# Input tiles and half slabs queued in order of use, constants held back, and the first norm's bias rows loaded before the residual tiles

### What is the reference?

```python
def trunk(x, ...):
    for i in range(DEPTH):                       # DEPTH = 2
        if i % N_MIXERS == 0:
            h, s = gla_mixer(x, ...)             # q, k, v, r and a low-rank gate from x @ w_in
        else:
            h, s = conv_mixer(x, ...)
        x = layer_norm(ALPHA * x + h, ln1_g[i], ln1_b[i])
        x = layer_norm(ALPHA * x + mlp(x, mlp_w_up[i], mlp_w_down[i]), ln2_g[i], ln2_b[i])
    return x, ...

def gla_mixer(x, s0, w_in, w_gate_up, b_gate, norm_g, w_o):
    proj = x @ w_in
    q, k, v, r, gl = jnp.split(proj, [...], axis=-1)
    log_a = jax.nn.log_sigmoid(gl @ w_gate_up + b_gate) / GLA_TAU
    o, s = gla_core(q, k, v, log_a, s0)
    o = o * lax.rsqrt(jnp.mean(jnp.square(o), axis=-1, keepdims=True) + RMS_EPS) * norm_g
    return (o * jax.nn.silu(r)) @ w_o, s
```

### Which lines change?

Four things change place; no arithmetic is changed.

- POOL: half slab 0 goes before tile i=1, the tiles i=1 to 4 follow, then half slab 1, glw and rst. Slabs 2 and 3, which went out together at i=2, go out one at a time at i=6 and i=10, each ahead of the tile of that step.
- SP: only the identity and the parameters go at once. `rowA` waits for half slab 0, `w_g4` and the masks for half slab 1.
- PE, DVE, ACT: the first five tiles are multiplied by half 0 first and then by half 1. The transposes run two tiles ahead at the start; those of i=5 stand before the product of i=4. The two gl products move behind i=5.
- SP, before the first norm: `rowB` is loaded before the residual tiles, after a wait for `gate(15)`, instead of at t=8.

```diff
@@ sync_program
             e.dma_start(out=ident[:], in_=cst_d[:, C_ID:C_ID + 128]).then_inc(*inc("c_id", by=16))
+            e.dma_start(out=prm[:], in_=prm_d[:, :]).then_inc(*inc("c_prm", by=16))
+            q.wait_ge(*at("slab", 0))
+            e.dma_start(out=rowA[:], in_=rows_d[0]).then_inc(*inc("c_row", by=16))
+            q.wait_ge(*at("slab", 1))
             e.dma_start(out=rowB[:, 0:512], in_=w_g4[:, :]).then_inc(*inc("c_wg", by=16))
-            e.dma_start(out=prm[:], in_=prm_d[:, :]).then_inc(*inc("c_prm", by=16))
-            e.dma_start(out=rowA[:], in_=rows_d[0]).then_inc(*inc("c_row", by=16))
             e.dma_start(out=mask[:], in_=cst_d[:, C_MASK:C_MASK + 256]).then_inc(*inc("c_mask", by=16))
...
+            q.wait_ge(*at("gate", NSTEP - 1))
+            e.dma_start(out=rowB[:], in_=rows_d[2]).then_inc(*inc("rows", 0, 1, by=16))
             for t in range(NT):
...
                     q.wait_ge(*at("gate_x", NSTEP - 1))
-                    e.dma_start(out=rowB[:], in_=rows_d[2]).then_inc(*inc("rows", 0, 1, by=16))
@@ pool_program
             x_load(0)
+            load(1)
             x_load(1)
-            load(1)
             x_load(2)
+            x_load(3)
+            x_load(4)
             load(2)
             e.dma_start(out=glw[:], in_=w_gl.rearrange("(k p) n -> p k n", p=128)).then_inc(*inc("glw", by=16))
-            x_load(3)
             e.dma_start(out=rst[:], in_=cst_d[:, C_RST:C_RST + 576]).then_inc(*inc("rst", by=16))
...
-                if i == 2:
-                    load(4)
-                if i + 4 < NT:
+                if i in (6, 10):
+                    load(3 + (i == 10))
+                if i + 4 < NT and i:
                     x_load(i + 4)
@@ tensor_program
-            for i in range(3):
-                x_transpose(i)
-                if i == 2:
+            x_transpose(0)
+            x_transpose(1)
+            for i in range(5):
+                if i:
+                    q.wait_ge(*at("xT_in", i - 1))
+                else:
                     q.wait_ge(*at("xTs"))
-                    r_product(0, 0)
-            x_transpose(3)
-            q.wait_ge(*at("xT_in", 0))
-            r_product(1, 0)
-            q.wait_ge(*at("xT_in", 1))
-            r_product(2, 0)
-            for i in range(3):
+                r_product(i, 0)
+                if i < 4:
+                    x_transpose(i + 2)
+            for i in range(5):
                 r_product(i, 1)
-            q.wait_ge(*at("glw"))
-            gl_product(4)
-            for i in range(3, NT):
+            for i in range(5, NT):
...
-                if i in (4, 8, 12):
+                if i in (5, 8, 12):
+                    if i == 5:
+                        q.wait_ge(*at("glw"))
+                        gl_product(4)
                     gl_product(i // 4 - 1)
```

More of the change, by code:

```diff
@@ L855, in vector_program @@
             x_evac_d(3)
-            for i in range(3):
+            x_evac_d(5)
+            for i in range(5):
                 rg_half(i)
-            gl_evac(4)
-            for i in range(3, NT):
+            for i in range(5, NT):
                 if i % 2 == 0 and i + 1 < NT:
@@ L862, in vector_program @@
                 rg_half(i)
-                if i in (4, 8, 12):
+                if i in (5, 8, 12):
+                    if i == 5:
+                        gl_evac(4)
                     gl_evac(i // 4 - 1)
@@ L1222, in scalar_program @@
             x_evac_a(0)
-            x_evac_a(2)
             for a in range(2):
-                for i in range(2):
+                for i in range(5):
+                    if a == 0 and i in (0, 2):
+                        x_evac_a(i + 2)
                     silu(i, a)
-            silu(2, 0)
-            silu(2, 1)
-            for i in range(3, NT):
+            for i in range(5, NT):
                 if (i + 1) % 2 == 0 and i + 1 < NT:
```

### What does the profiler show before the change?

One profiled execution on the slowest core, in us unless ns is written; L12 is line 12 of the kernel. 1 busy time (PEld: TensorE's weight loads), 2 busy tenths in 40 slices (PEclk: granted clock), 3 DMA queues, 4 the chain that ended last, 5 costly groups with the idle time before them and its releaser, 6 DMA issues.

```text
span 1635.4 us, 24979 instructions; the slowest of 8 cores (1627.9 to 1635.4 us)
## 1 busy us (share of the span) xinstructions
PE 1563.8 (96%) x8736; PEld 817.3 (50%) x8736; DVE 867.8 (53%) x1293; ACT 574.3 (35%) x1302; POOL 187.2 (11%) x217
## 2 busy tenths in 40 slices
PE   3899999986999999999999999999999999999997
PEld 1345555553554454454555555555554554544543
DVE  1236677665943343343349856569733433433469
ACT  1255665643741030130136622236620220310344
POOL 3341111001210000000012311002200000000000
PEclk9899999998999999999999999999999999999998
DMA  8834442366043113303303444330411330330214
GB/s 119 96 60 102 81 111 76 80 150 189 1 81 53 21 32 53 52 1 53 52 8 32 64 41 40 52 56 1 78 25 29 52 52 1 52 53 4 48 56 158
DMA packets 105519, 96.56 MB, mean 59 GB/s; under 512 B 37426, under 2 KB 97714, under 8 KB 105396
## 3 DMA queue, kind: packets, MB, share of 16 engines
q0 software_dynamic: 80528, 54.88, 24.8%
q1 hardware_dynamic: 24868, 40.08, 7.6%
HBM read 132.11 MB, written 17.70 MB: 92 GB/s over the span
## 4 chain that ended last, share of the span: by engine, by line
PE 89%; DMA 3%; DVE 3%; issue 2%; ACT 2%; POOL 1%; DVEq 0%; ACTq 0%; SPq 0%; POOLq 0%
PE pb L424 42%; PE pb L692 33%; PE pb L528 4%; PE pb L473 3%; DMA xin_s<-xp 3%; PE pb L707 1%; PE pb L635 1%; ACT sqo_s L1392 1%; DVE xr_s L1142 1%; PE pb L454 1%; DVE S_s L948 1%; PE pb L644 1%; PE pb L588 1%; PE pb L586 1%; DVE H_s L873 1%
## 5 line engine op out<-in xcount | busy, mean ns | idle before, releaser
L424 PE MATMUL pb<-xT_s,ring_s 128*128 128x424 bf16 (+2 forms) x3776 | 692.5, 344 | 0.0
L692 PE MATMUL pb<-ring_s,H_s 128*128 128x512 bf16 (+1 forms) x2720 | 600.1, 381 | 3.7 <-DVE ogp_s L980 2.9
L424 PEld LDWEIGHTS pb<-xT_s,ring_s 128*128 128x128 bf16 x3776 | 368.0, 98 | 307.4 <-issue 3.1
L692 PEld LDWEIGHTS pb<-ring_s,H_s 128*128 128x128 bf16 (+1 forms) x2720 | 266.7, 99 | 317.7 <-issue 12.5
L1339 ACT ACTIVATE sqt_s<-pb 128x424 f32<-128x424 f32 (+1 forms) x320 | 167.1, 523 | 634.1 <-PE pb L424 631.3
L1142 DVE SCALAR_TENSOR_TENSOR xr_s<-xr_s,pb 128x1024 f32<-128x1024 f32 (+1 forms) x170 | 207.4, 1220 | 255.7 <-PE pb L692 255.4
L1056 DVE SCALAR_TENSOR_TENSOR H_s<-pb,sqt_s 128x424 bf16<-128x424 f32 (+1 forms) x320 | 190.6, 597 | 258.1 <-ACT sqt_s L1339 257.8
L1151 DVE SCALAR_TENSOR_TENSOR xr_s<-xr_s,sm_s,rowA_s 128x1024 f32<-128x1024 f32 (+1 forms) x68 | 87.0, 1281 | 8.2 <-DMA rowB_s<-rows 8.2
L1159 DVE SCALAR_TENSOR_TENSOR xr_s<-xr_s,sm_s,rowB_s 128x1024 f32<-128x1024 f32 (+1 forms) x68 | 89.8, 1325 | 0.0
L1392 ACT ACTIVATE sqo_s<-xr_s,sm_s 128x1024 bf16<-128x1024 f32 (+1 forms) x68 | 78.1, 1148 | 6.4 <-ACT sm_s L1390 0.2
L385 POOL CAST xn_s<-xr_s 128x1024 bf16<-128x1024 f32 (+1 forms) x51 | 58.9, 1158 | 180.3 <-DVE xr_s L1159 166.4
(11 more groups left out here) (143 smaller groups left out, 997.7 us busy)
## 6 DMA issues: line engine op xcount, KB each, us to landing
ring_s<-mlp_w_up POOLq DMA_DIRECT2D x16, 1024.0 KB, 12.0
ring_s<-mlp_w_down POOLq DMA_DIRECT2D x16, 1024.0 KB, 13.0
S_s<-sg SPq DMA_DIRECT2D x32, 256.0 KB, 2.8
gs<-S_s SPq DMA_DIRECT2D x32, 256.0 KB, 2.3
xr_s<-xp SPq DMA_DIRECT2D x16, 512.0 KB, 10.1
yp<-xr_s SPq DMA_DIRECT2D x16, 512.0 KB, 2.7
ring_s<-conv_w_in POOLq DMA_DIRECT2D x24, 256.0 KB, 6.8
xin_s<-xp POOLq DMA_DIRECT2D x16, 256.0 KB, 7.8
```

The costliest lines, as they stand in the source:

```text
L424: ins = e.matmul(pb[b][:, 0:n], lhsT=ring[:, slot, c, m * 128:(m + 1) * 128], rhs=src[:, c, n0:n0 + n], start=(c == 0), stop=(c == NCH - 1))
L692: ins = e.matmul(pb[p[a]][0:r, :], lhsT=src[:, c, 128 * t:128 * t + r], rhs=ring[:, (slab + a) % NSLOT, c, :], start=(c == 0), stop=(c == ...
```

### How fast was the old version?

| | |
|---|---|
| median of 3 runs | 1637.5 us (1635.17 to 1842.87) |
| the profiled execution's own time | 1636.49 us |
| its span, core 3, the slowest | 1635.4 us |
| spans of the other cores | 1627.9 to 1633.3 us |
| PE busy | 1563.8 us, 96% of the span |
| DVE, ACT, POOL busy | 867.8, 574.3, 187.2 us |
| the chain that ended last, by engine | PE 89%, DMA 3%, DVE 3%, issue 2%, ACT 2%, POOL 1% |
| POOL's queue, SP's queue | 54.88 MB, 40.08 MB |

### What did the forecast say?

TensorE, busy 96% of the span, was taken as the bound, so only its stalls and low-clock stretches could be won. Span 1635.4 - 11.9 (first stage) - 8.2 (rowB wait) = 1615.3, plus 1.1: 1616.4, forecast 1616, range 1607 to 1624.

### Did it help?

The edit saved 1.0% of the run time.

The changed kernel takes 1618.7 us in the median (1615.9 to 1619.5) against 1636.5 (1635.2 to 1637.5) for the kernel before; the ratio is 0.9897 [0.9884, 0.991], so some 17 to 18 us, 1.0 to 1.1%, are gone. The forecast was 1616 within 1607 to 1624. The profiled execution took 1615.92 us with a span of 1614.9 us on core 4; the other cores span 1607.6 to 1614.8.

What follows compares the result with a forecast made beforehand.

Steps and rivals of the forecast that it cites:

- Tile i=5 lands at 33: First stage: landing of the input tile PE first stands long for, summed from transfer times; 33 us, bounds 30 and 36.
- 34.4 by the Trainium skill: First stage: if queues share engines, tile i=5 comes at 34.4 instead of 33, making the predicted time 1.4 us longer.
- 70.0 us of work from there, with a start at the lower clock in it: First stage: PE's work from tile i=5 to the q products, 56.8 us as before plus added products; end 103.0.
- Tile 14: 4 us, at most 5.3: First stage: PE's wait for tile 14 behind slab 3, restart included; 4 us, bounds 0.4 and 5.3.
- End of the stage at 107.0: Start of the q products: 103.0 plus 4 for tile 14, against 118.87 before; 11.9 us shorter.
- Tile 10 covered by 2 us: First stage: tile 10, queued behind slab 2, arrives about 2 us before PE wants it, so no wait.
- The norm: 8.2 us less, nothing for the restart: First norm: DVE's wait for rowB goes, 8.2 us; PE still stands 4.1; restart gain 0, bounds 0 and 2.3.
- Core 3 stands for the slowest: Whole kernel: core 3, slowest before at 1635.4 us, was taken to represent the slowest core after the change.
- A: First stage: tile i=5 at 30 and 0.4 us wait at tile 14; 1610, or 1607 with norm restart won; chance 0.2.
- B: First stage bound by its bytes: tile i=5 at 36, 5.3 at tile 14, 2 at tile 10; 1622; chance 0.2.
- D: After tile i=5: half products at the lower clock, 1.89 us more each; slower than before, up to 1673; chance 0.02.
- E: Input loads: tiles and slabs land in another order than issued, only the 8.2 us remain; 1628; chance 0.02.

Runs made afterwards that it cites:

- slab 3 late: Changed kernel with slab 3 issued at i=13, behind the last input tile, instead of at i=10 ahead of tile 14: 1614.0 us, ratio 0.9864.
- both moves: Changed kernel with slab 3 issued at i=13 and tile i=5's transposes behind the second-half products of i=0 to 3: 1605.5 us, ratio 0.9816.
- the front alone: Changed kernel with the rowB edit undone, the rest of the change kept: 1629.1 us; ratio 0.9953 to the kernel before.

### Why the prediction came out as it did

The time lay in the range, and both mechanisms, the waits of the front and the wait for rowB, were as described. Of the terms several were off, in opposite directions, and they nearly cancel; that the sum is so close is in part luck. By the steps, on core 4:

- *Tile i=5 lands at 33.* It landed at 31.9 (31.3 to 32.5 on the cores), but the parts of the sum do not agree with the landings. Half slab 1 and rst, issued at 7.46 and 9.22 (transfers, size and us to landing):

```profile
ring_s<-gla_w_in POOLq DMA_DIRECT2D x1, 1024.0 KB, 20.6
...
rst_s<-cst POOLq DMA_DIRECT2D x1, 144.0 KB, 20.4
```

Slab 1 landed at 28.1, where the terms up to it and rowA add up to 26.6 at most. From there to tile i=5 passed 3.8 us, where the sum has 4.2 + 1.3 + 1.6 = 7.1. The term of 4.2 for glw and rst is the one that missed most: both were there 1.6 us behind slab 1 (1.3 to 2.5 on the cores), while in the execution with slab 3 late they took 1.3 to 4.5, and tile i=5 came later with them. Why this part varies stays open. SP's row shows why the 1.6 us for w_g4 and the masks may have been charged too much: w_g4 goes out at 28.12 behind slab 1 and lands 6.7 us later, behind the tile. That is argued, not shown.

```profile
28.12 0.33 SPq L247 DMA_DIRECT2D rowB_s<-wg  x1
```

- *34.4 by the Trainium skill.* The Trainium skill, "DMA: Bandwidth & Descriptors", section "Issuing engines are not separate DMA queues", has SP's and GpSimd's transfers share the same engines. The runs agree where they can tell: 768 KB of constants in front on SP's queue make the first product, for which POOL's transfers are awaited, 3.3 us later (21.7 against 18.4), and 2.8 us later with both moves, on cores 0 to 3 (21.1 against 18.3). At tile i=5 they can't tell: 34.2 with the constants first, but 33.9 in the execution with slab 3 late, which holds them back.
- *70.0 us of work from there, with a start at the lower clock in it.* This term failed too, on core 4 and four others. From 32.03 to 106.50 are 74.5 us; 6.7 of these belong to tile 14 (below), which leaves 67.8. The difference, 2.2, is the slow start: transposes and a pair take 6.3 us slow and 4.0 otherwise, and here everything behind the wait ran at full clock. The prediction said that PE would have "stood as long" as before 62 us, and put the first-half products of i=0 to 3 into that stand in the next sentence without counting that they fill it up to 29.5: what stays is a wait of 2.48 us. On cores 0, 1 and 6, with 4.46, 3.06 and 3.15, the slow start was paid as forecast, and these three end the stage latest, at 106.8 to 107.9.
- *Tile 14: 4 us, at most 5.3.* The term that failed on the other side, and by its own parts it was small: a wait of 2.3 to 3.0 and 1.85 for the restart are 4.2 to 4.9. The mechanism was right, and so was the 10.9 us from its issue to when PE wants it; slab and tile together took 14.8 us rather than 13.2 to 13.9, the last piece alone 11.8 where the earlier trace rows had 8.2 to 10.8. Why it is slower here stays open: SP's queue moved nothing in that stretch, and on core 7 the same piece took 8.4. The wait was 4.05, and from 82.70 to the next transposes at 93.32 pass 10.6 us, where a tile otherwise takes 3.9: 6.7 in all, 2.7 more than forecast and above its bound. On core 7 the wait was 0.9.
- *End of the stage at 107.0.* 106.5: -1.0 - 2.2 + 2.7 = -0.5.
- *Tile 10 covered by 2 us.* No wait at tile 10 on any core.
- *The norm: 8.2 us less, nothing for the restart.* PE's wait is 4.05 as forecast. The pair behind it is 1.3 us quicker, within the bounds of 0 to 2.3. rowB lands at 349.75, xr 0 at 351.5, and the first z evacuation at 352.77 waits for neither.
- *Core 3 stands for the slowest.* It does not: core 4 ends 3.0 us behind it, half of it from the stage's end and half from the stretch up to the norm, and in the other executions core 1 and core 0 were the last, so the median of 1618.7 lies 2.8 us above the profiled execution. This is what separates 1618.7 from the 1616 forecast.

Of the rivals, A's short wait at tile 14 occurred on core 7 alone, B's tile at 36 not in this execution (in that of the front alone it landed at 35.6 on core 5), and D's stretch of products at the lower clock is absent: the pair after tile 14's is back at 3.6 us. That the change does what it says (against E) is seen in the landings: slab 0 at 14.0 us, tile i=1 at 16.1, slab 1 at 28.1, tile i=5 at 31.9.

### What carries over to other kernels?

A transfer that is moved off a start must be placed behind the issue of what the bound engine waits for next, in the same queue: the three slab pieces ahead of tile 14 cost 6.7 us, and swapping the two issues took that away. Where several late inputs lie on one path, an earlier start is eaten by the next wait; it counts (2.8 to 3.3 us here) only when the later ones are gone, so remove them together and look at the latest core, whose spread costs as much as the mean. Work that needs nothing new is best queued ahead of what waits for a late tile: moving one tile's transposes behind ready products was worth 4.4 us at the end of the stage.

### What did the runs show of the hardware?

The clock does not answer to the length of a wait alone. Behind waits of 0.71 and 2.48 us the rows above are at full pace, behind 3.64, 4.05, 4.46 and 7.02 us the products are slow; but 2.12 us in the kernel before was followed by a slow pair, and at tile i=5 after the change core 1 was slow behind 3.06 us and core 2 was not behind 3.10. More plainly: between the stage's end and the norm's wait the same work took 264.1 us on most cores, 265.5 on a few (core 4 of the change is one) and 259.1 to 262.8 on others, with nearly the same list of waits. In the kernel with both moves, cores 6 and 0 make the same wait of 1.16 us and differ in the product that follows. Core 6, then core 0, timeline:

```profile
163.08 0.27 PE L586 MATMUL pb<-identb_s,ogp_s 128*128 128x128 bf16 x2 [1.16 <-DVE H_s L883]
...
164.33 3.55 PE L535 MATMUL pb<-ring_s,xT_s 128*128 128x256 bf16 x16
```

```profile
160.87 0.27 PE L586 MATMUL pb<-identb_s,ogp_s 128*128 128x128 bf16 x2 [1.16 <-DVE H_s L883]
...
162.12 1.92 PE L535 MATMUL pb<-ring_s,xT_s 128*128 128x256 bf16 x16
```

And the granted clock in those stretches of 10 us (columns as above), core 6 and core 0:

```profile
157.35:167.35 10.00, 8.84 (x75) 6.41 (x74) 5.09 (x18) 6.29 (x18) 0.00 (x0) 0.85 0.15 41
```

```profile
155.14:165.14 10.00, 8.79 (x86) 6.77 (x86) 6.08 (x20) 7.07 (x21) 0.00 (x0) 1.00 0.14 41
```

Three such dips, of some 1.6 us each, lie between core 0's 259.1 us and core 6's 264.1; no list of waits shows them. And a landing varies between executions of one front: tile i=5 started at 32.0 us as a mean over the cores in the profile of the change, at 33.9 in that of slab 3 moved to i=13.
